# Products that nobody reads, made by TensorE in two kinds of waits

**Profile.** The page is one execution under the profiler, slowest core; times in us unless marked ns, Lnnn a source line. Parts: engine busy times, 40 slices in busy tenths (PEclk is TensorE's granted clock), DMA queues, the critical chain, the costliest instruction groups (busy, mean ns, idle before and its releaser), DMA issues.

```text
span 1758.5 us, 21101 instructions
## 1 busy us (share of the span) xinstructions
PE 1689.5 (96%) x8834; PEld 1094.1 (62%) x8834; DVE 755.8 (43%) x1276; ACT 493.3 (28%) x649; POOL 51.8 (3%) x32
## 2 busy tenths in 40 slices
PE   7999999999999999999989999999989999999997
PEld 7998877888444443444348999988854444444343
DVE  5775477753122221222146777784422222222222
ACT  5345356533200000000034565664330000000000
POOL 2000000000000000000022000010000000000000
PEclk9999999999899999999999999999989999999999
DMA  9655534354999999999984545455489999999996
GB/s 314 213 191 169 168 122 142 128 208 162 401 420 427 428 427 428 428 427 427 427 326 140 164 136 155 145 173 167 187 348 421 428 427 428 427 427 427 428 428 256
DMA packets 102374, 531.68 MB, mean 302 GB/s; under 512 B 11764, under 2 KB 28680, under 8 KB 76936
## 3 DMA queue, kind: packets, MB, share of 16 engines
q1 hardware_dynamic: 101904, 530.16, 76.6%
q10 hardware_dynamic: 344, 0.13, 0.0%
q0 software_dynamic: 32, 0.02, 0.0%
HBM read 528.19 MB, written 2.10 MB: 302 GB/s over the span
## 4 chain that ended last, share of the span: by engine, by line
PE 82%; DMA 13%; DVE 2%; ACT 2%; issue 1%; ACTq 0%; SPq 0%; DVEq 0%
PE PS L609 31%; PE PS L890 16%; PE PS L920 13%; PE PS L850 7%; DMA DOUBLE<-in_moe_w_up 6%; DMA OVD<-in_moe_w_up 6%; PE PS L692 5%; PE PS L862 1%; PE PS L863 1%; PE PS L777 1%; PE PS L1020 1%; PE PS L1046 1%; PE PS L639 1%; ACT HI L1126 1%; PE PS L1025 0%
## 5 line engine op out<-in xcount | busy, mean ns | idle before, releaser
L890 PE MATMUL PS<-DOUBLE,AREA 128*64 128x512 f32 x1280 | 346.4, 596 | 19.6 <-DMA DOUBLE<-in_moe_w_up 7.9
L1483 DVE TENSOR_TENSOR LO<-ring,HI 128x2048 fp32r<-128x2048 f32 (+1 forms) x124 | 267.1, 2155 | 179.7 <-ACT HI L1126 179.5
L1126 ACT ACTIVATE HI<-ring 128x2048 fp32r<-128x2048 f32 (+1 forms) x124 | 223.7, 1804 | 275.6 <-PE PS L609 229.2
L890 PEld LDWEIGHTS PS<-DOUBLE,AREA 128*64 128x64 f32 x1280 | 105.9, 137 | 230.2 <-issue 229.5
L1810 DVE TENSOR_TENSOR X<-PS,X 128x512 f32<-128x512 f32 x128 | 82.6, 686 | 350.6 <-PE PS L863 350.5
L890 PE MATMUL PS<-OVD,AREA 128*64 128x512 f32 x512 | 230.3, 596 | 0.0
L920 PE MATMUL PS<-DOUBLE,AREA 128*64 128x512 f32 x640 | 171.5, 599 | 1.8
L1305 ACT ACTIVATE AREA<-PS 128x512 f32<-128x512 f32 x16 | 9.6, 597 | 547.8 <-PE PS L890 547.8
L609 PE MATMUL PS<-HI,XTH 128*128 128x512 f32 (+1 forms) x672 | 159.9, 379 | 2.4 <-ACT HI L1126 2.4
L609 PE MATMUL PS<-LO,XTH 128*128 128x512 f32 (+1 forms) x672 | 152.6, 368 | 0.0
L609 PE MATMUL PS<-HI,XTL 128*128 128x512 f32 (+1 forms) x672 | 152.5, 368 | 0.0
(11 more groups left out here) (291 smaller groups left out, 1840.0 us busy)
## 6 DMA issues: line engine op xcount, KB each, us to landing
DOUBLE<-in_moe_w_gate SPq DMA_DIRECT2D x48, 2048.0 KB, 20.4
DOUBLE<-in_moe_w_down SPq DMA_DIRECT2D x40, 2048.0 KB, 24.1
DOUBLE<-in_moe_w_up SPq DMA_DIRECT2D x32, 2048.0 KB, 23.3
ring<-in_a_w_in SPq DMA_DIRECT2D x48, 1024.0 KB, 5.1
OVD<-in_moe_w_gate SPq DMA_DIRECT2D x16, 2048.0 KB, 24.8
WIDED<-in_moe_w_up SPq DMA_DIRECT2D x16, 2048.0 KB, 22.6
OVD<-in_moe_w_up SPq DMA_DIRECT2D x16, 2048.0 KB, 27.1
OVD<-in_moe_w_down SPq DMA_DIRECT2D x14, 2048.0 KB, 27.2
```

The costliest lines, as they stand in the source:

```text
L890: last = pe.matmul(PS[64 * e:64 * e + 64, up, :], m_["XG"][:, c, 64 * e:64 * e + 64], slot(units[e])[:, kk, :], start=(c == 0), stop=(c == ...
L1126: act.activation(HI[s % 2][:, :, 0:n], ring[PLACE[u]][:, :, 0:n], ACT.Copy).then_inc(sem("hi_ready"), 1)
L1483: tt(LO[PLACE[u]][:, :, 0:n], ring[PLACE[u]][:, :, 0:n], HI[s % 2][:, :, 0:n], ALU.subtract)\
```

**Starting point.**

| | before |
|---|---|
| median of 3 runs (lowest to highest) | 1760.97 us (1759.13 to 1762.47) |
| profiled execution, time | 1760.14 us |
| its span | 1758.5 us |
| TensorE products (PE), busy | 1689.5 us, 96% of the span |
| VectorE (DVE), busy | 755.8 us, 43% |
| ScalarE (ACT), busy | 493.3 us, 28% |
| mean granted clock of TensorE | 0.99 |
| read from memory | 528.19 MB, mean 302 GB/s |
| chain that ended last, by engine | PE 82%, DMA 13%, DVE 2%, ACT 2%, issue 1% |

**Computes.**

```python
def moe_ffn(xn, router_w, router_b, w_gate, w_up, w_down):
    bsz, s, d = xn.shape
    xt = xn.reshape(bsz * s, d)
    scores = jax.nn.sigmoid((xt @ router_w).astype(jnp.float32))
    sel = scores + router_b.astype(jnp.float32)
    grp_score = jnp.sum(lax.top_k(sel.reshape(-1, N_GROUPS, EXPERTS_PER_GROUP), 2)[0], axis=-1)
    gmask = jax.nn.one_hot(jnp.argmax(grp_score, axis=-1), N_GROUPS, dtype=jnp.bool_)
    masked = jnp.where(jnp.repeat(gmask, EXPERTS_PER_GROUP, axis=-1), sel, -jnp.inf)
    _, eidx = lax.top_k(masked, TOP_K)
    w = jnp.take_along_axis(scores, eidx, axis=-1)
    w = w / jnp.sum(w, axis=-1, keepdims=True)
    gates = jnp.sum(jax.nn.one_hot(eidx, N_EXPERTS, dtype=jnp.float32) * w[..., None], axis=1)
    hg = jnp.einsum('td,edf->tef', xt, w_gate)
    hu = jnp.einsum('td,edf->tef', xt, w_up)
    a = jax.nn.silu(hg) * hu * gates[..., None].astype(xt.dtype)
    y = jnp.einsum('tef,efd->td', a, w_down)
    return y.reshape(bsz, s, d)
```

**Patch.** A helper `keep_on` makes plain float32 products of the matrix of ones with the first columns of X into a PSUM bank that is free then. `route` calls it with four products of 512 columns ahead of its wait for the mask. The last pair of each layer calls it with products of 512, 512 and 256 columns ahead of its wait for the activated products. Nobody reads the results, and no semaphore is touched.

```diff
             logits(3).then_inc(sem("logits"), 1)
 
+            def keep_on(bank, *columns):
+
+
+                for n in columns:
+                    pe.matmul(PS[:, bank, 0:n], ONES, X[:, 0, 0:n], start=True, stop=True)
+
             def route(l):
 
+                keep_on(0, 512, 512, 512, 512)
                 pe.wait_ge(sem("mask_ready"), l + 1)
                 pe.matmul(PS[:, 1, 0:N_EXP], TRI_R[:, :], MK[:, 0, :], start=True, stop=True)
...
                         if prev:
                             pe.wait_ge(sem(m + "x_added"), 8 * j)
                         gather(m, j + 1)
+                    if whole and not following:
+                        keep_on(4, 512, 512, 256)
                     pe.wait_ge(sem(m + "a_ready"), 2 * j + 2)
```

**Predicted.** The expert layers were taken as bound by the full-rate DMA weight stream, so earlier gains count only where it stood still. Gains of 1.8, 2.4, 3.4 and 1.7 us make 9.3, less 2 us: 1753.5 us, range 1749.5 to 1758.5.

**After the run.** New time over old: 0.9965, so close to no change.

The changed kernel takes 1753.36 us (median of 20 runs, 1750.2 to 1758.74) beside 1759.16 us for the kernel before (20 runs, 1756.05 to 1762.47). The ratio is 0.9965 with a 95% interval of 0.9957 to 0.9973, so 6.2 us less (4.7 to 7.6); the two medians lie 5.8 us apart. The mean granted clock over the runs rises from 0.9905 (35 runs of the kernel before, taken beside the experiments) to 0.9983 (the 20 runs of the changed one).

What follows compares the result with a forecast made beforehand.

Steps and rivals of the forecast that it cites:

- The idle products fit into the waits: Mask and last-pair waits: idle products of 3.7 and 2.3 us at most fit at full clock, 0.4 and 0.2 us to spare.
- The gain at the mask: From the mask wait to the first pair: a kept clock passes on 1.8 us in layer 0, 2.4 us in layer 1.
- The gather's own part: 32 gather records before the first pair's products: about 0.19 us each at half clock against 0.116, so 2.4 us.
- The gain in the last pair: Last pair: half of the half-clock time comes back, 3.4 of 6.8 us in layer 0; 1.7 us in layer 1.
- Two us taken off: At the mask: the clock may fall all the same in some runs, so 2 us less gain is counted.
- The total: Whole kernel: 1753.5 us predicted, range 1749.5 to 1758.5, chance of faster 0.85.

**Why the prediction was right, and which of its steps missed.**

The main cause of the 6.2 us is the clock of TensorE. Without the idle products TensorE stood idle for 4.1 us (4.4 in layer 1) ahead of the mask and 2.5 us ahead of the last pair's transposes; the granted clock fell to 0.50, and the work right behind each wait ran at 1.2 GHz. With them the clock stays at 1.00: the gather ahead of the first expert product took 3.84 us in place of 6.34, and from the last pair's final up products to its last down product the core took 21.5 us in place of 24.55 in layer 0 and 22.9 in layer 1. With a quarter of the idle products, in the same places, the clock fell at the mask all the same, the gather of layer 0 took 6.32 us, and the kernel was 2.3 us faster (0.4 to 4.0), where the whole change beside it was 4.9 us faster (3.2 to 6.5).

- **The idle products fit into the waits.** Forecast from the gather's rate, at most 3.7 and 2.3 us. They took 3.68 and 2.42 us and left 0.55 and 0.19 us idle at full clock. Right on their effect; the last pair's came out 0.1 us over the bound, without pushing anything back. The time to the mask stayed 6.04 us.
- **The gain at the mask, 1.8 us in layer 0 and 2.4 us in layer 1.** The mechanism was right, that a gain ahead of the weight stream counts by what the stream had stood still. In layer 0 TensorE gained 2.56 us, and the stretch of weight products behind it was 429.76 us before and 429.73 after, so all of it passed on; the term was too small. The gather's own part, forecast at 2.4 us (the row of 11 records in 2 us gives 2.1), measured 2.50. What passes on had been sized by the busy share of the DMA (0.70, so 0.6 us lost in 2), while the same row moved 131 GB/s where its full rate is some 430; by bytes the pause was worth about 2.8 us, an estimate. In layer 1 TensorE gained 2.99 us, and the stream took it in: the bytes moved were 5.1 us ahead of the kernel before at 1300 us and 7.9 us at 1305 us, behind the pause. But 2.73 us of TensorE's lead went again in the 430 us that follow, and the forecast had no term for this. With the mask's idle products alone the kernel was 1.9 us faster (0.4 to 3.5), where this term forecast 4.2: it is the step that missed most.
- **What took it.** A weight transfer is done when all 16 of its landings are in: in the eleven longest waits for weights of layer 1 in each trace, TensorE started 0.13 to 0.14 us after the last one. In the first trace of the changed kernel the DMA had moved each amount of bytes 7.4 us earlier than before, from 1310 us to 1725 us. But the last of the 16 landings of a transfer came 6.7 us after the first, where it was 3.9 us before, so the slowest engine was only 4.9 us ahead, and TensorE waits for that one. The Trainium skill, "DMA: Bandwidth & Descriptors", section "Why a DMA increments its semaphore by 16 and not by 1", says that only the full 16 means that all data have landed; the traces agree, with TensorE starting 5.1 us earlier at the last pair while the bytes were 7.4 us ahead.
- **Whether the change brings the lag.** The spread was 4.1 us in another execution of the same kernel, whose stretch was 430.6 us in place of 432.6, and 6.3 us with a stretch of 432.1 us in a kernel whose layer 1 had no idle products at the mask. In layer 0 it was 4.0 us at 870 us both before and after the change, and nothing was lost there. The lag differs by execution; what makes a DMA engine lag, and whether the change has a share in it, stays open.
- **The gain in the last pair, 3.4 us and 1.7 us.** They measured 3.06 and 1.41 us in the traces, 4.5 of 5.1 us: some of the half-clock time is a wait for ScalarE's copy, which took 0.60 us at either clock. The last pair's products alone gave 3.7 us (1.9 to 5.3), which does not exclude the 5.1. The weak step is that one execution stood for all: the 6.8 us of half clock in layer 0 were read from one trace, and in another execution with the same wait of 2.53 us they were 3.4 us, with 22.92 us in place of 24.55 to the end of the down products.
- **Two us taken off because the clock may fall at the mask all the same.** In the five traces of kernels with all four idle products ahead of a mask, it did so at two of the eight masks that had them, in both cases within these products. That cost 0.6 us and 0.3 us, since the clock was back before the gather. So the reason was sound and its price too high; about as much was lost elsewhere, in the lag of a DMA engine and, in the one other trace without idle products at the last pairs, in a fall of 3.4 us in place of 6.8 at the last pair of layer 0.
- **The total, 1753.5 us.** That it came out within 0.2 us of the measured 1753.36 is luck. The forecast started from 1760.97 us, the median of three runs, where 20 runs gave 1759.16, and took 7.5 us off, where the medians lie 5.8 us apart: 1.8 and 1.7 us that offset each other.

The profiles of the kernel before and of the kernel after, from layer 1's first to its last pair, show the lag as waits (TensorE's line, what it waited for: us in total, times, longest). Before:

```profile
PE PS L890 <- DMA OVD<-in_moe_w_up: 4.1, 4, 1.5
PE PS L890 <- DMA DOUBLE<-in_moe_w_up: 4.1, 4, 1.6
PE PS L890 <- DMA DOUBLE<-in_moe_w_gate: 3.0, 2, 1.6
PE PS L890 <- DMA OVD<-in_moe_w_gate: 2.9, 2, 1.4
```

After:

```profile
PE PS L897 <- DMA DOUBLE<-in_moe_w_up: 6.0, 5, 1.4
PE PS L897 <- DMA DOUBLE<-in_moe_w_gate: 4.1, 3, 1.4
PE PS L897 <- DMA OVD<-in_moe_w_up: 3.3, 4, 1.4
PE PS L897 <- DMA OVD<-in_moe_w_gate: 2.8, 2, 1.4
```

That is 14.1 us in 12 waits before and 16.2 us in 14 waits after: 2.1 of the 2.73 us that TensorE lost again are these waits for weights.

**What to carry to other kernels.**

Price a low clock by the instructions that run under it and stand on the path, not by its length: the time at half clock fell by some 27 us a run (twice the rise of the mean clock from 0.9905 to 0.9983, times 1760 us), and the kernel gained 6.2 us. In the profile before, the half clock lasted some 31 us at the four places; 5.8 us of that TensorE stood idle for the mask, the fronts and tails there became 10.0 us shorter without it, and 2.7 of these were lost again to late weights. Work that keeps the clock has to fit into the wait also when it runs slower than planned: where the clock fell within them, the four idle products took 5.38 us in place of 3.68 and ran past the mask. One product of 512 columns in the same wait did not keep the clock. Where a stream of transfers paces the engine, a head start is worth what the slowest DMA engine makes of it, and how long the clock stays down should be read from several executions before it goes into a sum.

**What the runs showed that was not expected.**

- The clock can also fall amid the weight stream, after a wait for the DMA that is longer than the usual 1.4 us: after 2.33 us in one execution (0.50 over 700 to 703 us) and after 2.42 us in another (mean 0.59 over 1527 to 1531 us). It came back after 3.4 us each time. So a lagging DMA engine can cost clock as well. The length of the wait alone does not decide it: after waits for the DMA of 2.15 and 2.98 us in two other executions the clock stayed at 1.00.
- The half clock lasted 3.4, 6.8 or some 10 us at the same places of different executions and kernels.
- The Trainium skill, "TensorE: Matmul & The Clock Gate", section "Terms", puts the penalty at the throttled time times 1 less the clock's ratio. An estimate by that page for the 27 us of half clock that went is 13.5 us. The runs gave 6.2 us, and the measurement decides: here that price holds only for time in which TensorE's work is what the core waits for. At the last pair of layer 0, where it nearly was, 6.8 us of half clock gave 3.06 us.
- Within one layer the landings of one transfer drift apart: from 1.6 us at 1290 us to 3.9 us at 1700 us in the kernel before. What holds a DMA engine back was not looked into.
